# The first expert layer's x transposed by VectorE instead of TensorE, with w1 and w3 laid out eight rows to a partition

## The edit

The rows of w1 and w3 are taken eight to a partition (row 8p + j of the matrix on partition p) instead of two to a partition and group, so the k-th slice of x is every eighth column, `x[:, k::8]`. x of the next block is loaded by four transfers, one for each quarter of the columns; quarter q goes to partitions 32q to 32q+31, and there the four sets of 32 tokens lie side by side. One VectorE transposition, which works on 32x32 squares, then makes the whole turned tile `xTr` in SBUF (in the loop after `low` of group 8, before the gate; in the first block after the second half of the gate). TensorE's `turn_x` is gone from every block; ScalarE and VectorE read `xTr` where they read PSUM. The first block's x, which TensorE picks out of SBUF, is taken with the same stride of eight. The load past the last block shrinks to one row in each quarter.

```diff
+    buf_q = buf_d.rearrange("(b g t) (q d) -> q t b g d", g=4, t=32, q=4)
...
+        xTr = at(36976, D)
...
-                    mat = (w1, w3)[g % 2] if g < 8 else w2
-                    rows = mat[l].rearrange("e (j p i) n -> p (e j) (i n)", p=P, i=2)
-                    src = rows[:, bass.ds(e * (KD // 2) + (g // 2 if g < 8 else g - 8), 1), :]
+                    if g < 8:
+                        rows = (w1, w3)[g % 2][l].rearrange("e (p j i) n -> p e j (i n)", p=P, i=2)
+                        src = rows[:, bass.ds(e, 1), g // 2, :]
+                    else:
+                        rows = w2[l].rearrange("e (j p i) n -> p (e j) (i n)", p=P, i=2)
+                        src = rows[:, bass.ds(e * (KD // 2) + g - 8, 1), :]
...
                 with pool.Fori(1, nb) as b:
                     pool.wait_ge(m["tx"], b)
-                    pool.dma_start(xg, buf_v[:, bass.ds(b + 1, 1), :].rearrange("p a d -> p (a d)")).then_inc(m["xg"], 16)
+                    for q in range(4):
+                        pool.dma_start(xg[32 * q:32 * q + 32, :].rearrange("t (g d) -> t g d", g=4),
+                                       buf_q[q][:, bass.ds(b + 1, 1), :, :].rearrange("t a g d -> t (a g) d")).then_inc(m["xg"], 16)
...
-            def turn_x():
-                for k in range(KD):
-                    ins = pe.transpose(ps[:, 4 + k // 4, (k % 4) * P:(k % 4 + 1) * P],
-                                       pairs(xg)[:, k // 2, k % 2, :], ident)
-                return ins
...
                     parts(ps[:, 3, :], xTh[:, k + 1, :], xl[:, k + 1, :], 7, 1, 1, False, True).then_inc(m["used"], 1)
-                    pe.wait_ge(m["xg"], b * 16 + 16)
-                    turn_x().then_inc(m["tx"], 1)
                     pe.wait_ge(m["ye"], b + 1)
...
-                def high_x(b, bank=4):
+                def high_x(b):
                     act.wait_ge(m["tx"], b + 1)
-                    go(xTh.rearrange("p k n -> p (k n)"), psf[:, bank * 512:(bank + 2) * 512], ACT.Copy).then_inc(m["high"], 1)
+                    first = isinstance(b, int)
+                    if not first:
+                        act.wait_ge(m["used"], used(b - 1, 7))
+                    go(xTh.rearrange("p k n -> p (k n)"), psf[:, 0:2 * 512] if first else xTr, ACT.Copy).then_inc(m["high"], 1)
...
+                def turn_x(b):
+                    v.wait_ge(m["xg"], b * 64)
+                    v.transpose(xTr, xg.rearrange("p (g r j) -> p j g r", g=4, j=KD)).then_inc(m["tx"], 1)
+
                 def rest(b):
                     for g in range(1, 9):
                         low(b, g)
+                    if not isinstance(b, int):
+                        turn_x(b + 1)
                     gated(b, 0)
                     low_g(b, 0)
                     gated(b, 1)
+                    if isinstance(b, int):
+                        v.wait_ge(m["used"], used(b, 7))
+                        turn_x(b + 1)
                     low(b, 9)
...
+def eighths(a):
+
+    return a.rearrange("t (p b) -> t b p", p=P)
```

More of the change, by code:

```diff
@@ L910, in experts @@
                 pool.wait_ge(m["used"], nb * PAIRS + 3)
-                pool.dma_start(xg, buf_v[:, bass.ds(nb + 1, 1), :].rearrange("p a d -> p (a d)")).then_inc(m["xg"], 16)
+                for q in range(4):
+                    pool.dma_start(xg[32 * q:32 * q + 1, :], buf_v[0:1, bass.ds(nb + 1, 1), :].rearrange("p a d -> p (a d)")).then_inc(m["xg"], 16)
                 for i, (t, j) in enumerate(tiles_of(2 * l + 2)):
@@ L1183, in picked_rows @@
                 for k in range(KD):
-                    ins = mm(ps[:, k // 4, (k % 4) * P:(k % 4 + 1) * P], pairs(hall[:, t, :])[:, k // 2, k % 2, :], hotb[:, t, :],
+                    ins = mm(ps[:, k // 4, (k % 4) * P:(k % 4 + 1) * P], eighths(hall[:, t, :])[:, k, :], hotb[:, t, :],
                              t == 0 and k % 4 == 0, t == NT - 1 and k % 4 == 3)
-                return ins
-            def turn_x():
-                for k in range(KD):
-                    ins = pe.transpose(ps[:, 4 + k // 4, (k % 4) * P:(k % 4 + 1) * P],
-                                       pairs(xg)[:, k // 2, k % 2, :], ident)
                 return ins
@@ L1832, in experts @@
                 act.wait_ge(s_scat, 16 * 2 * (NT - 1))
-                high_x(0, 0)
+                high_x(0)
                 high(0, 1)
@@ L1847, in experts @@
                 act.wait_ge(m["yst"], nb * 16 + 16)
-                act.wait_ge(m["xg"], nb * 16)
+                act.wait_ge(m["xg"], nb * 64)
                 go(ss[:, 0:1], ones[:, 0:1], ACT.Copy).then_inc(m["done"], 1)
@@ L2433, in low, with low_x @@
                 v.tensor_tensor(wl[:, g], wx[:, g], whs[g % NH].bitcast(F32), ALU.subtract).then_inc(m["low"], 1)
-            def low_x(b, dst, bank):
+            def low_x(b, dst, src):
                 m = moe
                 v.wait_ge(m["high"], made(b, "x"))
-                v.tensor_tensor(dst.rearrange("p k n -> p (k n)"), psf[:, bank * 512:(bank + 2) * 512],
+                v.tensor_tensor(dst.rearrange("p k n -> p (k n)"), src,
                                 xTh.rearrange("p k n -> p (k n)").bitcast(F32), ALU.subtract).then_inc(m["low"], 1)
@@ L2444, in first_x @@
                 low(0, 0)
-                low_x(0, xTl0, 0)
+                low_x(0, xTl0, psf[:, 0:2 * 512])
             def experts(l):
@@ L2476, in experts @@
                     low(b, 0)
-                    low_x(b, xTl, 4)
+                    low_x(b, xTl, xTr)
                     rest(b)
```

## The program it belongs to

```python
def moe(h, w_router, b_router, w1, w3, w2):
    ...                                    # each token picks 2 of 16 experts
    padded = (counts + MOE_BLOCK - 1) // MOE_BLOCK * MOE_BLOCK      # MOE_BLOCK = 128
    ...
    buf = jnp.zeros((P, D), h.dtype).at[dest].set(h[tok_s])
    block_e = jnp.minimum(jnp.searchsorted(pad_end, jnp.arange(nb) * MOE_BLOCK, side='right'), N_EXPERTS - 1)

    def expert_block(args):
        xb, e = args
        return (jax.nn.silu(xb @ w1[e]) * (xb @ w3[e])) @ w2[e]

    out = lax.map(expert_block, (buf.reshape(nb, MOE_BLOCK, D), block_e)).reshape(P, D)
    return jnp.zeros((N, D), h.dtype).at[tok_s].add(out[dest] * w_s[:, None].astype(h.dtype))
```

## Baseline

| | |
|---|---|
| median of 3 runs | 2461.29 us (2457.35 to 2463.47) |
| the profiled execution | 2461.31 us, span 2459.7 us |
| granted TensorE clock, mean | 0.971 |
| TensorE busy | 2321.2 us (94%) |
| VectorE busy | 1625.6 us (66%) |
| ScalarE busy | 946.8 us (38%) |
| chain that ended last | TensorE 81%, DMA 9%, VectorE 4%, ScalarE 2% |
| first expert layer | about 580 us to 1240 us of the span |

### One profiled run, no edit

How to read it: one execution, slowest core, us unless ns; L and a number is a source line. 1 busy time by engine, 2 the same in 40 slices (tenths; PEclk the granted TensorE clock), 3 DMA queues, 4 the chain that set the end, 5 groups by cost and what they waited for, 6 DMA issues and landing times.

```text
span 2459.7 us, 42712 instructions
## 1 busy us (share of the span) xinstructions
PE 2321.2 (94%) x16387; PEld 1553.2 (63%) x16388; DVE 1625.6 (66%) x2005; ACT 946.8 (38%) x1167; POOL 427.6 (17%) x461
## 2 busy tenths in 40 slices
PE   6999989999999999999969999999999899999984
PEld 3555534457888888888847887666644455555542
DVE  2899985447898889888976651677534633454544
ACT  3000014115777777777754232466421111111111
POOL 0633431220000000000020000211000223233323
PEclk8999989999999999999989999999999899999997
DMA  9111075539999999999992132212543979999997
GB/s 342 58 44 59 34 293 167 182 113 402 421 401 388 380 395 383 385 389 392 378 380 81 62 124 104 87 54 75 193 154 140 412 313 376 404 421 420 420 420 309
DMA packets 154320, 649.12 MB, mean 264 GB/s; under 512 B 27866, under 2 KB 42874, under 8 KB 99458
## 3 DMA queue, kind: packets, MB, share of 16 engines
q1 hardware_dynamic: 126624, 577.40, 59.7%
q0 software_dynamic: 16192, 57.53, 6.5%
q10 hardware_dynamic: 11426, 13.12, 1.5%
HBM read 595.13 MB, written 52.86 MB: 263 GB/s over the span
## 4 chain that ended last, share of the span: by engine, by line
PE 81%; DMA 9%; DVE 4%; ACT 2%; issue 2%; POOL 1%; SPq 0%; ACTq 0%; DVEq 0%; POOLq 0%
PE ps L970 78%; DMA arena<-in_w_dram 6%; DMA chunk<-in_w_ada_dram 1%; ACT arena L1616 1%; DVE arena L2380 1%; PE ps L1212 1%; PE ps L1190 1%; PE ps L1196 1%; DMA arena<-h_d,uix 1%; PE ps L1059 1%; POOL arena L769 0%; DMA buf_d<-arena 0%; PE ps L1586 0%; DMA arena<-in_w_ada_dram 0%; DMA arena<-buf_d,slots 0%
## 5 line engine op out<-in xcount | busy, mean ns | idle before, releaser
L970 PE MATMUL ps<-arena 128*32 128x256 f32 (+5 forms) x10296 | 1188.7, 407 | 38.9 <-DVE arena L2380 12.3
L970 PEld LDWEIGHTS ps<-arena 128*32 128x32 f32 (+1 forms) x10296 | 652.5, 129 | 521.1 <-issue 318.5
L2433 DVE TENSOR_TENSOR wl<-wx,wh 128x2048 fp32r<-128x2048 f32 x228 | 511.1, 2285 | 18.5 <-ACT wh L1616 18.5
L1616 ACT ACTIVATE arena<-ps 128x256 f32<-128x256 f32 (+5 forms) x389 | 176.4, 478 | 864.0 <-PE ps L970 616.9
L1616 ACT ACTIVATE wh<-wx 128x2048 fp32r<-128x2048 f32 x228 | 432.4, 1915 | 80.8 <-PE ps L970 75.9
L2380 DVE COPY arena<-arena 128x2048 f32<-128x2048 f32 x180 | 222.7, 1297 | 273.1 <-PE ps L970 228.8
L970 PE MATMUL ps<-wh,xT 128*128 128x512 f32 x1184 | 379.2, 394 | 1.2 <-issue 0.7
L970 PEld LDWEIGHTS ps<-wh,xT 128*128 128x128 f32 x1184 | 222.5, 188 | 53.1 <-issue 1.2
L2502 DVE SCALAR_TENSOR_TENSOR arena<-arena,par 128x768 f32<-128x768 f32 x232 | 241.1, 1112 | 0.0
L970 PE MATMUL ps<-wl,xT 128*128 128x512 f32 x608 | 239.4, 394 | 0.0
L970 PE MATMUL ps<-wh,gT 128*128 128x512 f32 x608 | 199.5, 399 | 0.0
(11 more groups left out here) (362 smaller groups left out, 2267.1 us busy)
## 6 DMA issues: line engine op xcount, KB each, us to landing
wx<-in_w_dram SPq DMA_DIRECT2D x228, 1024.0 KB, 8.4
arena<-in_w_dram SPq DMA_DIRECT2D x192, 1024.0 KB, 21.8
arena<-in_w_ada_dram SPq DMA_DIRECT2D x40, 1024.0 KB, 8.6
craw<-in_w_in_c_dram SPq DMA_DIRECT2D x8, 2048.0 KB, 8.7
buf_d<-arena POOLq DMA_DIRECT2D x1, 14848.0 KB, 57.5
arena<-buf_d POOLq DMA_DIRECT2D x19, 512.0 KB, 10.0
buf_d<-arena POOLq DMA_DIRECT2D x19, 512.0 KB, 7.7
arena<-in_w_in_ab_dram SPq DMA_DIRECT2D x8, 1024.0 KB, 12.6
```

What stands on the lines that cost most here:

```text
L970: return pe.matmul(bank_ap, lhsT, rhs, start=first, stop=last)
L1616: return act.activation(out_, in_, f, **kw)
L2433: v.tensor_tensor(wl[:, g], wx[:, g], whs[g % NH].bitcast(F32), ALU.subtract).then_inc(m["low"], 1)
```

## Expected

It took TensorE to bound the first expert layer. 0 to 2 us saved over 19 blocks, with about half a microsecond possibly lost in the first block, summed to about 1 us gained: 2460 us, likely between 2450 and 2470 us.

## On the chip

The kernel now needs 0.59% more time.

The changed kernel takes 2475.07 us (median of 4 runs, 2472.85 to 2476.5) against 2460.97 us for the kernel before (4 runs): 14.1 us more, ratio 1.0059 with a 95% interval of 1.0047 to 1.0072. It is slower, by more than the 0.3% that the prediction held for unlikely, and outside its range of 2450 to 2470 us.

What follows compares the result with a forecast made beforehand.

Steps and rivals of the forecast that it cites:

- the 0.3% that the prediction held for unlikely: Whole kernel: slower by over 0.3% had chance 0.17, within 0.3% chance 0.68, faster by over 0.3% chance 0.15.
- its sum: Whole kernel: all gains and costs together were put at about 1 us gained.
- a stride of eight elements: VectorE's transposition reads its input so; named as the strongest way to a slower kernel, about 2482 us.
- nothing comes back in the loop: Expert blocks: of 0.95 us taken off TensorE per block, some 0.05 to 0.1 us saved; 0 to 2 us over 19.
- the reason given: Before the w2 products: TensorE needs the low half of g, whose chain gets no shorter; turn_x only filled that time.
- taken as 1.2 us: VectorE's added transposition in each block, priced by the one of that size at 1.2 us.
- The 1.90 us for which VectorE waited before the gate: VectorE before the gate: the added transposition fits in this wait, so the gate is not delayed.
- priced at threefold: VectorE's transposition at three times 1.2 us: overruns its wait by 1.8 us, delays turn_g(0) over 1 us in 18 blocks.
- expected to cost half a microsecond: First block: the transposition stands before low of group 9 and may cost TensorE about half a microsecond, once.
- The side terms: Four x loads: GpSimd has the issue time; smaller pieces cost DMA time, of which some 8% is free.

## Afterwards

### Why the prediction was wrong

**The main cause of the 14 us is the picking of the first block's x, which the prediction left out.** The changed kernel must read h with columns eight floats apart when TensorE picks the first x by products with a one-hot matrix, ahead of the loop. At the same granted clock of 1.00 (2.4 GHz) the weight loads of these products went from 196 to 335 ns, and a load with its product from 0.12 to 0.24 us. The pick has 96 such pairs and grew by 11.2 us; 10.2 us of that arrived on the path, where VectorE and ScalarE wait for the x (40.78 us to the first x before, 50.96 us after). With the new layout alone, and the blocks' x still turned by TensorE, the way to the first x was as long (50.92 us) and the kernel took 2469.65 us against 2461.67 us. With only the first block of the changed kernel put back to its old layout it took 2463.43 us, so 12 of the 14 us were gone. The prediction priced the loop, 19 times over, and took the new stride in `picked_rows`, which does the picking, as costing nothing: its sum has no term for it. It had even named the danger, "a stride of eight elements", but for VectorE alone.

A cost of the stride stands in the Trainium skill: its page "SBUF — State Buffer", section "Door 1: The DMA port swizzle", says that SBUF is read at full bandwidth while neighbouring accesses fall into the same 16-byte line, so that the free stride ends at 4 floats. VectorE's transposition, 2.33 us with eight floats between elements against 1.21 us for a transposition of the same size elsewhere in the kernel, agrees, and so do the picking's weight loads at 2.4 GHz (196 ns two floats apart, 335 ns eight apart). TensorE's transpositions do not: with the columns of x eight floats apart their weight loads took 193 ns (median), with two floats 209 ns.

**That nothing comes back in the loop was right, and for the reason given.** 0.95 us of transpositions left TensorE in each block, and the block period went from 35.25 to 35.24 us. TensorE now waits 0.8 us per block for the low part of the gated activations, the end of a chain of TensorE's turn of them, ScalarE's copy and VectorE's subtraction that ends 2.0 us after the turn began and that the removed transpositions had covered. With seven of the eight transpositions simply left out, and nothing added, 17 blocks took 599.29 us against 599.31 us. So it was not VectorE's new transposition that ate the gain; there was none to eat.

**Its explanation was too simple all the same.** That chain is not the only one just behind TensorE. With TensorE's turn of the gated activations moved ahead of one more group of products, more of its work covered the chain. Yet where VectorE had no transposition to do (and TensorE made only one of its eight) a block took 35.22 us, 0.03 us less than before, and where VectorE had its transposition it took 35.43 us, 0.2 us more. In the first of these TensorE waited in three places, for the gate, for the low part of the gated activations and for the low part of w2's second group (0.44, 0.55 and 0.44 us per block by the rows of its weight loads, which overlap its products). In the kernel before, VectorE has 30.4 us of work and some 4.8 us of waits in a block of 35.2 us. That these waits stand in a circle of handoffs with TensorE and ScalarE is a reading of the code; which link sets the 35.2 us was not isolated.

**VectorE's transposition was taken as 1.2 us and measured 2.33 us.** The 1.90 us for which VectorE waited before the gate did not hold it: they were overrun by 0.4 us. A quarter of a microsecond reached the gate, and TensorE was not held up by it, as its own products ran until then. So the stride was noticed as a risk for VectorE, priced at threefold, and came as about twofold, without effect on the loop's pace. (Threefold would have overrun the wait by 1.7 us by the prediction's own figures, not 1.8.)

**In the first block the transposition was expected to cost half a microsecond and cost 2.1 us.** There it stands ahead of the low part of w2's second group, which TensorE waits for, and nearly its full 2.22 us arrived at TensorE: from the first x to the next block it took 40.26 us against 38.15 us. With the first block's layout and pick put back, this cost stays (40.19 us), and the kernel is 1.8 us slower than the one before.

**The side terms held.** GpSimd issues the four x loads of a block in 2.4 us and then waits for some 30 us, and the DMA kept up: with w1 and w3 read in strides for every block and everything else as before, the 17 periods took 599.28 us.

The sum of what the two traces show is 10.2 us for the pick, 2.1 us in the first block, -0.3 us in the loop: 12 us, inside the interval of 11.6 to 17.7 us that the ratio gives. The two profiled executions themselves are 11.5 us apart (that of the changed kernel was its fastest of four). A stretch of 40 matmuls ahead of the pick, which the change does not touch, took 11.51 us before and 9.81 us after, because the granted clock was 0.85 in the one and 1.00 in the other:

```profile
525.30:536.81 11.51, 11.51 (x42) 6.58 (x43) 4.96 (x5) 1.44 (x3) 0.00 (x0) 0.85 0.45 154
```

```profile
525.32:535.13 9.81, 9.81 (x42) 5.99 (x43) 4.95 (x5) 1.44 (x3) 0.00 (x0) 1.00 0.55 180
```

It is no effect of the new layout: with the old layout in the pick and TensorE's turn of g moved, the stretch also took 9.81 us at 1.00. Another 1.2 us between the two executions arise behind the first expert layer; one stretch of 150 matmuls there took 26.72 us at a granted clock of 0.99 and 28.78 us at 0.92.

### What to carry to other kernels

When a layout of an operand changes, list every reader of it and price each one by its stride, the ones outside the loop as well: a pick executed once, on the path, cost more here than 19 passes of the loop together. Before counting work taken off the busiest engine as a gain, look for what the instruction behind it waits for, and when that ends: here 0.95 us of work that ran while another chain of 2 us was under way was worth nothing. Compare two instructions only at the same granted clock; the mean of a short stretch in which the clock falls mixes two speeds. And an experiment that leaves work out may change the data that a later stage branches on; compare the stage's own time in the trace, not the total.

### What was not expected of the hardware

- TensorE's weight loads of full float32 products took 196 ns with columns two floats apart and 335 ns with eight, both at a granted clock of 1.00; the weight loads of its transpositions took 209 and 193 ns for the same two strides. Why the two kinds differ was not tried.
- At the lower clock level the stride hardly counted: at a granted clock of 0.50 (1.2 GHz) the pick's loads took 331 ns with columns two floats apart (in the kernel with seven of the eight transpositions left out) and 338 ns with eight (in the changed kernel). So the loads eight floats apart took the same time at either level.
- VectorE's 32x32 transposition of 128x1024 floats took 1.21 us on one input and 2.33 us (2.22 us in the first block) with the elements of a row eight floats apart.
